# PE's branch of the last expert group moved to after its first expert, with reordered weight loads and four wider memory pieces

**Trace summary.** How to read it: one execution, slowest core, us unless ns; L and a number is a source line. 1 busy time by engine, 2 the same in 40 slices (tenths; PEclk the granted TensorE clock), 3 DMA queues, 4 the chain that set the end, 5 groups by cost and what they waited for, 6 DMA issues and landing times.

```text
span 1708.4 us, 30499 instructions
## 1 busy us (share of the span) xinstructions
PE 1590.8 (93%) x12549; PEld 1280.3 (75%) x12549; DVE 940.6 (55%) x1612; ACT 683.7 (40%) x1031; POOL 32.8 (2%) x42
## 2 busy tenths in 40 slices
PE   6999998987878788999999999999999999899999
PEld 5987865655545455788888678888788889678887
DVE  4887451111111111576668867667767677667766
ACT  5555442100000001444545464445545454654543
POOL 3000000000000000000000200000000000000000
PEclk9999999999999999999999999999999999999999
DMA  9645489999999999846464535564464554136460
GB/s 292 227 152 184 173 335 427 403 429 429 428 428 429 428 429 426 280 172 221 163 205 164 165 99 195 174 218 156 147 217 170 198 173 137 62 124 217 158 215 25
DMA packets 166786, 413.08 MB, mean 242 GB/s; under 512 B 5895, under 2 KB 131164, under 8 KB 154428
## 3 DMA queue, kind: packets, MB, share of 16 engines
q1 hardware_dynamic: 164656, 407.99, 63.8%
q0 software_dynamic: 1824, 4.03, 0.9%
q10 hardware_dynamic: 236, 0.06, 0.0%
HBM read 410.27 MB, written 1.78 MB: 241 GB/s over the span
## 4 chain that ended last, share of the span: by engine, by line
PE 69%; DMA 20%; DVE 6%; ACT 4%; issue 1%; SPq 0%; ACTq 0%; DVEq 0%
PE bank L1361 18%; DMA odd_expert<-in_w_up_dram 18%; PE bank L688 10%; PE bank L689 10%; PE bank L690 10%; PE bank L1365 9%; PE bank L1093 3%; PE bank L1118 1%; DMA raw<-in_w_up_dram 1%; ACT whi L1581 1%; DVE wlo L2056 1%; DVE x L2094 1%; PE bank L702 1%; PE bank L871 1%; PE bank L1107 1%
## 5 line engine op out<-in xcount | busy, mean ns | idle before, releaser
L1361 PE MATMUL bank<-x,whi 128*128 128x512 f32 x1408 | 356.5, 393 | 1.8 <-DVE x L2094 0.9
L1361 PEld LDWEIGHTS bank<-x,whi 128*128 128x128 f32 x1408 | 255.8, 189 | 51.9 <-issue 2.5
L2597 DVE TENSOR_TENSOR wlo<-raw,whi 128x2048 fp32r<-128x2048 f32 x120 | 271.4, 2290 | 32.6 <-ACT whi L1903 27.1
L1903 ACT ACTIVATE whi<-raw 128x2048 fp32r<-128x2048 f32 x120 | 225.4, 1913 | 57.9 <-PE bank L690 57.9
L1365 PEld LDWEIGHTS bank<-x,wlo 128*128 128x128 f32 x1408 | 193.7, 190 | 13.5
L1365 PE MATMUL bank<-x,wlo 128*128 128x256 f32 x1408 | 200.8, 282 | 0.0
L2056 DVE TENSOR_TENSOR wlo<-raw,whi 128x2048 fp32r<-128x2048 f32 x67 | 154.4, 2313 | 63.5 <-ACT whi L1581 62.8
L688 PE MATMUL bank<-whi,hh_hi 128*128 128x512 f32 x352 | 138.1, 392 | 3.3 <-DVE hh_lo L2582 3.0
L1581 ACT ACTIVATE whi<-raw 128x2048 fp32r<-128x2048 f32 x67 | 127.0, 1908 | 33.2 <-PE bank L690 32.9
L689 PE MATMUL bank<-whi,hh_lo 128*128 128x512 f32 x352 | 137.5, 391 | 0.0
L690 PE MATMUL bank<-wlo,hh_hi 128*128 128x512 f32 x352 | 137.0, 389 | 0.0
(11 more groups left out here) (357 smaller groups left out, 2308.8 us busy)
## 6 DMA issues: line engine op xcount, KB each, us to landing
raw<-in_ffn_w_gate_dram SPq DMA_DIRECT2D x44, 1024.0 KB, 5.2
raw<-in_ffn_w_up_dram SPq DMA_DIRECT2D x44, 1024.0 KB, 6.3
raw<-in_ffn_w_down_dram SPq DMA_DIRECT2D x44, 1024.0 KB, 5.8
raw<-in_w_down_dram SPq DMA_DIRECT2D x16, 2048.0 KB, 24.2
odd_expert<-in_w_gate_dram SPq DMA_DIRECT2D x16, 2048.0 KB, 26.1
odd_expert<-in_w_up_dram SPq DMA_DIRECT2D x16, 2048.0 KB, 26.0
odd_expert<-in_w_down_dram SPq DMA_DIRECT2D x16, 2048.0 KB, 25.2
raw<-in_w_gate_dram SPq DMA_DIRECT2D x15, 2048.0 KB, 21.4
```

The source lines that it names most:

```text
L1361: pe.matmul(bank[:, :], hi[:, k, :], x_both[x][:, k, :, :].rearrange("p b n -> p (b n)"), start=k == 0, stop=False, skip_group_check=True)
L1903: act.activation(whi[:, c0_ % SPLIT, :], raw[:, c0_ % RAW, :], ACT.Copy).then_inc(hi_ready, 1)
L2597: dve.tensor_tensor(wlo[:, c0_ % SPLIT, :], raw[:, c0_ % RAW, :], whi[:, c0_ % SPLIT, :].bitcast(F32), ALU.subtract).then_inc(lo_ready, 1)
```

**Timings so far.**

| what | value |
|---|---|
| median of 3 runs | 1707.12 us (1706.61 to 1711.81) |
| profiled execution, its own time | 1710.19 us |
| its span in the trace | 1708.4 us |
| PE / DVE / ACT busy | 1590.8 us (93%) / 940.6 us (55%) / 683.7 us (40%) |
| experts, about 248 to 698 us of the span | slices 6 to 15 of 40 move 335 to 435 GB/s, most of them 426 to 429 |
| chain that ended last | PE 69%, DMA 20%, DVE 6%, ACT 4%, issue 1% |
| `odd_expert<-in_w_up_dram` in that chain | 18% of the span |
| `raw<-in_w_down_dram`, `odd_expert<-in_w_up_dram` | 2048 KB each, 24.2 and 26.0 us from issue to landing |

**Task.**

```python
def hierarchical_moe(h, ...):            # 256 tokens, each to 2 of 32 experts
    ...
    def expert_rows(args):
        xb, e = args
        g = xb @ w_gate[e]               # (1024, 512), 2048 KB in fp32
        u = xb @ w_up[e]                 # (1024, 512)
        return (jax.nn.silu(g) * u) @ w_down[e]   # (512, 1024)
    ...
    out = jnp.einsum('nk,nkd->nd', wts, y)

def memory_attention_2(q, mem_n, w_mem_kv, q_g, k_g):   # once per layer of the second block
    k, v = jnp.split(mem_n @ w_mem_kv, 2, axis=-1)      # (256, 1024) @ (1024, 512)
    k = rms_norm_2(k.reshape(B, M, MEM_HEADS, HEAD_DIM), k_g)
    ...

h = h + 0.5 * swiglu(rms_norm_2(h, ffn1_norm_g[0]), ffn1_w_gate[0], ffn1_w_up[0], ffn1_w_down[0])
```

**Change tried.** In the last group PE's branch on `extra` stands behind expert 0 of the group and no longer behind expert 2, so that three experts stand in each arm. The loads of group 0 are issued in another order: expert 2's down matrix and expert 3's gate and up matrices come ahead of expert 4's up matrix. The two loads of memory weights behind the experts wait until the last expert's down matrix has landed, and no longer only its up matrix. The turning of the memory moves from group 0 to the group behind it (`expert_group(1)`), and the second layer's columns are computed in 4 pieces of 128, in groups 3 to 6, in place of 8 pieces of 64. Groups 1 and 2 are no longer part of the loop. The counts that `m2_evac` is waited for change with the number of pieces.

```diff
--- before.py
+++ after.py
@@ -241,7 +241,8 @@
         kv1 = area(0, 2, 2 * CW)
         k2_t = [area(3072, 2, TOK), kv1[:, :, 0:CW]]
         v2_a = [area(3584, 2, CW), kv1[:, :, CW:2 * CW]]
-        PIECE = 2 * CW // (EXPERTS // EG)
+        PIECES, FIRST_PIECE = 4, 3
+        PIECE = 2 * CW // PIECES
         kb_t, vb_a = area(6144, 6, TOK), area(7680, 2, 768)
         cos_t, sin_t = area(9216, TOK), area(9472, TOK)
         scale_row = area(8704, TOK)
@@ -537,10 +538,14 @@
             sp.dma_start(up_home[:, :, :], ins["w_up"][0][EARLY].rearrange("(p k) n -> p k n", k=KT)).then_inc(early_up, 16)
             sp.wait_ge(main["raw_used"], 2)
             load_expert(4, 0, 0, raw_in[0])
-            sp.wait_ge(main["gu"], 1)
+            load_even_down(1)
+            sp.wait_ge(main["raw_used"], 5)
+            load_expert(3, 1, 0, alt_in[0])
+            sp.wait_ge(main["gu"], 2)
+            load_expert(3, 1, 2, alt_in[2])
             load_expert(4, 0, 2, raw_in[2])
-            load_even_down(1)
-            load_odd(1)
+            sp.wait_ge(main["y_full"], 4)
+            load_expert(3, 1, 4, alt_in[4])
             with sp.Fori(2, EXPERTS // 2 - 1) as y:
                 load_even_down(y)
                 load_odd(y)
@@ -549,7 +554,7 @@
             load_odd(EXPERTS // 2 - 1)
 
             sp.wait_ge(main["y_full"], 2 * EXPERTS - 2)
-            sp.wait_ge(alt_in[2], 16 * (EXPERTS // 2))
+            sp.wait_ge(alt_in[4], 16 * (EXPERTS // 2))
             for half, slot in enumerate(MEM2_SLOT):
                 src = ins["w_mem_kv_2"][0].rearrange("(k p) n -> p k n", p=P)[:, :, CW * half:CW * half + CW]
                 sp.dma_start(raw[:, slot, :].rearrange("p (k n) -> p k n", k=KT), src).then_inc(mem2_landed[half][0], 16)
@@ -1147,7 +1152,7 @@
                         if closes:
                             mm.then_inc(moe_done, 1)
 
-            def expert_group(g, first=False, last=False, experts=range(EG)):
+            def expert_group(g, first=False, last=False, turns=False, piece=None, experts=range(EG)):
                 for e in experts:
                     def arrived(slot):
                         if slot in PAIR_SECOND:
@@ -1169,22 +1174,23 @@
                         pe.wait_ge(main["selw"], g + 1)
                         turn_spread(0, 4 * g + 2)
                     elif not final:
-                        if first and e >= EARLY:
-                            turn_mem2(2 * (e - EARLY))
+                        if turns and e >= 2:
+                            turn_mem2(2 * (e - 2))
                         spread_out(e - 1, main, 4 * g + e)
                     if e == 0:
                         turn_spread(1, 4 * g + 3)
                         pe.wait_ge(main["evac"], 4 * g + 4)
                     down(e % 2, arrived, main, 4 * g + e + 1)
-                    if first and e >= EARLY:
-                        turn_mem2(2 * (e - EARLY) + 1)
-                    if last and e < 2:
-                        mem2_piece(g - 1 + e)
-                    elif e == 1 and not first:
-                        mem2_piece(g - 1)
+                    if turns and e >= 2:
+                        turn_mem2(2 * (e - 2) + 1)
+                    if piece is not None and e == 1:
+                        mem2_piece(piece)
                 if EG - 1 not in experts or last:
                     return
-                pe.wait_ge(m2_evac, g + 1)
+                if turns:
+                    pe.wait_ge(m2_evac, 1)
+                if piece is not None:
+                    pe.wait_ge(m2_evac, piece + 2)
                 pe.wait_ge(main["sel"], g + 2)
                 pe.wait_ge(main["evac"], 4 * g + 4)
                 gather(0, main, EG * SLOTS, ps[5], sel).then_inc(main["fill"], 1)
@@ -1192,17 +1198,19 @@
                 gather(1, main, EG * SLOTS, ps[6], sel).then_inc(main["fill"], 1)
 
             expert_group(0, first=True)
-            with pe.Fori(1, EXPERTS // EG - 1) as g:
-                expert_group(g)
+            expert_group(1, turns=True)
+            expert_group(2)
+            with pe.Fori(FIRST_PIECE, FIRST_PIECE + PIECES) as g:
+                expert_group(g, piece=g - FIRST_PIECE)
             pe.wait_ge(extra_ready, 1)
             extra = pe.value_load(extra_i[0:1, 0:1], min_val=0, max_val=MAX_ROUNDS - 1)
-            expert_group(EXPERTS // EG - 1, last=True, experts=range(EG - 1))
+            expert_group(EXPERTS // EG - 1, last=True, experts=range(1))
 
             with pe.If(extra > 0):
-                expert_group(EXPERTS // EG - 1, last=True, experts=range(EG - 1, EG))
+                expert_group(EXPERTS // EG - 1, last=True, experts=range(1, EG))
                 last_spread(False)
                 pe.wait_ge(main["evac"], EXPERTS)
-                pe.wait_ge(m2_evac, EXPERTS // EG + 1)
+                pe.wait_ge(m2_evac, PIECES + 1)
                 pe.matmul(ps[0][:, :], zeros[:, 0:P], zeros[:, :], start=False, stop=False,
                           skip_group_check=True).then_inc(over["spread"], 1)
                 with pe.Fori(0, extra) as r:
@@ -1441,7 +1449,7 @@
             turn(h, ((h_tile, 1), (h_ready, 3)))
             mem2_rows(1, ps[7], (0,), range(KT // 2, KT))
             mem2_rows(1, ps[7], (1,))
-            swiglu(0, 1, turn_mem2_keys, late_clear=True, beside_gate=lambda: pe.wait_ge(m2_evac, EXPERTS // EG + 3))
+            swiglu(0, 1, turn_mem2_keys, late_clear=True, beside_gate=lambda: pe.wait_ge(m2_evac, PIECES + 3))
             keep_busy(16, ps[7])
             turn(xn, (xn_ready, 12))
             c0 = ffn_starts[0] + 3 * PAIRS
@@ -1829,26 +1837,26 @@
                 act.wait_ge(s["y_full"], first_half)
                 act.activation(y_sb[:, 0:512], ps[6][:, :], ACT.Copy).then_inc(s["y0"], 1)
 
-            def expert_group(g, first=False, last=False):
+            def expert_group(g, turns=False, piece=None):
                 for e in range(EG):
                     expert_silu(main, 4 * g + e + 1)
                     if e == 0:
                         copy_spread(0, 4 * g + 3)
                         copy_spread(1, 4 * g + 4)
-                    if first and e >= EARLY:
-                        mem2_turned(2 * (e - EARLY))
+                    if turns and e >= 2:
+                        mem2_turned(2 * (e - 2))
                     expert_out(main, 8 * g + 2 * e + 1)
-                    if first and e >= EARLY:
-                        mem2_turned(2 * (e - EARLY) + 1)
-                    if last and e < 2:
-                        copy_piece(g - 1 + e)
-                    elif e == 1 and not first:
-                        copy_piece(g - 1)
-
-            expert_group(0, first=True)
-            with act.Fori(1, EXPERTS // EG - 1) as g:
-                expert_group(g)
-            expert_group(EXPERTS // EG - 1, last=True)
+                    if turns and e >= 2:
+                        mem2_turned(2 * (e - 2) + 1)
+                    if piece is not None and e == 1:
+                        copy_piece(piece)
+
+            expert_group(0)
+            expert_group(1, turns=True)
+            expert_group(2)
+            with act.Fori(FIRST_PIECE, FIRST_PIECE + PIECES) as g:
+                expert_group(g, piece=g - FIRST_PIECE)
+            expert_group(EXPERTS // EG - 1)
             act.wait_ge(extra_ready, 1)
             extra = act.value_load(extra_i[0:1, 0:1], min_val=0, max_val=MAX_ROUNDS - 1)
             with act.If(extra > 0):
@@ -2616,7 +2624,7 @@
             row_scale()
             diagonal_scales()
             split_to(moe_at + 2)
-            dve.wait_ge(m2_evac, EXPERTS // EG + 3)
+            dve.wait_ge(m2_evac, PIECES + 3)
             for layer in range(2):
                 rows_ = k2_t[layer]
                 link(dve.tensor_tensor(prob[:, layer, :].rearrange("p (t n) -> p t n", t=2), rows_, rows_, ALU.mult))
```

**Effect.** New time over old: 1.0016, so close to no change.

The changed kernel takes 1709.76 us (median of 20 runs, 1708.16 to 1713.73), against 1706.61 us for 20 runs of the kernel before. The ratio is 1.0016 with a 95% interval of 1.0010 to 1.0022: slower by 2.7 us (1.7 to 3.8), outside the forecast range.

The account below looks back on a forecast made before the run. The weight stream, about 428 GB/s, was taken to bound the experts, with PE behind only at the end. From 1707.1 us, 2.9 off for the earlier down product and 1.3 back for slowed matmuls gave 1705.5 us, range 1702 to 1708.5.

Parts of the forecast that it names:

- the hole at 302 us: Weight stream near 302 us: a hole worth about 2 us, expected to close because expert 3 ends earlier.
- I count zero: End of the weight stream: closing the hole near 302 us and losing about as much anew sum to zero.
- the new hole: Group 0: with expert 4's up matrix moved back, the queue holds one matrix until 256.82, losing about 2 us.
- the memory weights at nothing: Behind the experts: memory weights arrive later, but PE should reach them only around 696 us, so nothing is added.
- its cost was 6.9 us in the tail: Last group: the branch costs PE 4.30 us without an instruction, and matmuls behind it take 6.30 us, not 3.70.
- the data cap the gain: Expert 31: its down matrix lands at 690.0 to 690.5, so the product starts only 2.7 to 3.2 us earlier.
- a product at the slower clock follows the wait: Expert 31's down product: about 3 us of PE idling slows the matmuls behind it; 1.3 us off the gain.
- the move cost nothing: Behind expert 28: the branch falls where a 3.79 us memory piece stood, so PE should reach expert 30 in time.
- the strongest way to end slower: Next layer: memory weights issued 5 us later and feed-forward chunks delay PE 3 us beyond the gain; 1709.5 us.

**Why the prediction was wrong.**

It forecast 1705.5 us (1702 to 1708.5), a small gain; measured were 1709.76 us against 1706.61, 2.7 us slower by the ratio.

**What made it slower.** The main cause of the measured outcome is the two changes to the loads, taken together: expert 4's up matrix issued later in group 0, and the memory weights held back until the last down matrix has landed. With the branch moved and the memory work changed (the turning in group 1, four wide pieces in place of eight), but these two as before, the kernel took 0.9995 of the time before (0.9985 to 1.0004); with both it is the changed kernel, at 1.0016 (1.0010 to 1.0022). The difference of 0.0021 is 3.6 us and more than the 2.7 us lost. Each of the two alone, on top of the moved branch and the new memory work, gave 1.0005 (the load order) and 1.0006 (the late weights), about half each, but those intervals overlap with both ends, so their shares are not settled. The two kernels were measured in different series, each against the kernel before in its own; they were not measured side by side. And the single traces show little of the 3.6 us: from the first load into `gate_home` to the first work behind the experts it was 461.8 us with the loads as before and 462.2 us in the changed kernel. So the times show which part of the change costs, and the traces explain only the load order's share.

**How the new load order costs.** The prediction saw this one: with expert 4's up matrix issued later, the queue holds one matrix only between 250 and 257 us. All five traces with the new order moved 372 to 377 GB/s over the 30 us in which that lies, all six with the old order 394 to 403. Twenty GB/s over 30 us is 0.6 MB, at 428 GB/s 1.4 us, and it is never made up: 440 us later the five stand at 186.0 to 186.5 MB, and five of the six at 187.0 to 187.3 (the sixth, with the hole at 302 us that is told below, at 186.3). The last down matrix tells the same: in each of three pairs of traces that differ in the order alone, all with the new memory work, it landed later with the new order, by 1.1, 1.2 and 1.4 us. The delay shows in the time only where PE waits for that matrix. With the branch still in the tail PE comes to it later than it lands, and the new order showed no cost (1.0000 in the kernel before, and 1.0008 with and without it beside the new memory work); with the branch moved it went from 0.9995 to 1.0005, and from 1.0006 to 1.0016 with late weights.

**The step that failed: "I count zero".** The prediction asked whether the stream of weights can end sooner, and set the new hole against one at 302 us that would close. It did close, and on the two profiled executions the sum is zero as forecast, 423 and 424 GB/s over 440 us. But that hole was in the execution that was profiled, and not in every execution of the kernel before. The profiled one took 1710.19 us where the median is 1706.61. Two further traces with the same loads and the same turning in group 0 moved 409 and 412 GB/s at that place, where the profiled one had 339. In the profiled one PE had waited 2.66 us for expert 3's up matrix, its granted clock was 0.50 from 282 to 284 us (1.2 GHz, the lower of its two levels), and the loads of expert 6 were issued 2.5 to 2.9 us later than in those two. Up to the first work behind the experts the profiled execution took 462.6 us, and the one with late memory weights alone, a kernel level with it in time (0.9996), 458.8 us. So the closing of that hole gives back what such executions had not lost, and there the 1.1 to 1.4 us of the new one count in full. How often the kernel before has the hole is not known: two of the four traces with the turning in group 0 have it, one of them with the new load order. A second term of the sum, the memory weights at nothing, is in doubt too; it follows below.

**The branch.** That its cost was 6.9 us in the tail, that the data cap the gain, and that a product at the slower clock follows the wait were right in kind. The prediction had the last down product start 2.7 to 3.2 us sooner and then lose 1.3 us to the slower clock, 1.6 us gained in all. The last down matrix landed 1 to 1.5 us later than forecast (PE went on at 691.68 and not at 690 to 690.5; the up matrix ahead of it had landed at 686.2 and not at 685.1), so the product began 1.6 us sooner; it then took 3.35 us in place of 1.92, 1.4 us against 1.3 forecast. In the two traces the next step begins at 694.95 and 695.09: 0.1 us gained. The times agree: with the new load order and the late weights, moving the branch brought the ratio from 1.0017 to 1.0016, and with the new order alone from 1.0008 to 1.0005. Only with the loads as before did it bring it from 1.0008 (0.9997 to 1.0020) to 0.9995 (0.9985 to 1.0004), about 2.2 us and near the 1.6 forecast, but these intervals overlap. In the kernel before, with both pieces left in the last group, it cost 3.8 us (1.0022, 1.0011 to 1.0033): two gaps of 4.15 and 3.88 us and a run of matmuls at half the clock, and PE never caught up. Beside the new memory work, which takes both pieces out of that group, the move cost nothing (0.9995), as the prediction had it.

The Trainium skill, page "Runtime: NRT & Kernel Launch", section "Instruction fetch mechanics", says that a taken branch out of the window at hand has to wait until the target's instructions are fetched. The traces agree as to the first gap: it is 4.15 to 4.62 us long wherever the branch stands, and in each of the eleven traces one load of the queue named "instruction" lies in it. A second gap of 1.48 to 3.88 us, 30 to 68 matmuls further on, comes only with the longer arm; its cause is not shown.

**The memory weights.** The prediction put their delay at nothing, and named it as the strongest way to end slower, through PE's start of the next layer. The traces show no such way: PE never waited for them, ScalarE's wait of 2.86 us for the first chunk did not reach PE, and from the first matmul on them to the feed-forward layer it is 15.37 or 15.38 us in all eleven traces. Held back in the kernel before, they changed nothing (0.9996, 0.9985 to 1.0007). Yet in each of three pairs that differ in them alone, all with the new memory work, the time is higher by 0.0009 to 0.0011 of itself with them late. Each pair is within its uncertainty; their mean, 0.0010, is clear of zero by an estimate that takes the six intervals as independent (0.0002 to 0.0018), but all three compare kernels of different series. No trace shows a place for it, and the last down matrix even landed 0.1 to 0.7 us sooner with the weights held back. This half of the cause stays open.

So does the 1.0008 (0.9997 to 1.0020) of the new memory work alone. Two things go with that work. The mean granted clock, averaged over each kernel's executions, is 0.984 to 0.985 in all seven kernels that have it, and 0.986 to 0.988 in the four that have not. And with the branch moved and nothing else but this work added, the last down matrix landed 454.6 us behind the first load into `gate_home` and not 452.4, though nearly as many bytes had moved by 440 us (187.0 and 187.2 MB). Whether either costs time is not shown.

**What to carry to other kernels.**

A hole in one trace is a fact of one execution: before its closing is entered in a sum, compare that execution's own time with the kernel's median, and look for the hole in a second trace. In a stretch that a stream of loads bounds, count the bytes that are in the queue at each moment; an order that helps the next consumer but lets the queue run down to one transfer is paid once and carried to the end of the stream, where it counts if an engine waits for the last transfer. A fixed stall is worth moving only to where its engine has slack, and the gain is capped by what arrives next.

**What the runs showed of the hardware.**

The stream runs out slowly: in the changed kernel, with nothing behind the last two matrices, the DMA share went 0.59, 0.49, 0.31, 0.02 over 684 to 692 us and the rate 246, 205, 131, 8 GB/s. PE went on with the last matrix 5.5 us after the one ahead of it; in the three other traces where PE waited for it, 4.8 to 5.2 us (in two of them with the memory weights behind it), so the slow end costs little more than the 4.9 us of a matrix in the full stream. The Trainium skill, page "DMA: Bandwidth & Descriptors", section "Queues, rings and completion order", says that a copy is split over up to 16 engines, each with its own ring; the falling share would fit engines that finish one by one, which no view here shows engine by engine.

Outside the stretch that was changed, executions differ by as much as the effect. Up to the first load into `gate_home` it took 233.5 to 236.5 us, and from the feed-forward layer to the end 992.7 to 996.0 us, with no relation to what was changed.

In the second of these the granted clock goes with the difference. About 750 us behind the first matmul of the feed-forward layer PE pauses for 2.3 us in the slowest and in the fastest trace alike. In the slowest (996.0 us, the new memory work alone) the clock then stood at 0.50 for about 10 us, and so it did in the next slowest (995.9 us); in the two fastest (992.7 and 993.1 us) it stayed at 1.00 through the same place. So equal work with an equal pause ran at either of the two levels, by the execution.
